# Experts of a two-layer trunk: plain fp32 products on tiles of 32 array columns, with a ring of 1 MB weight pieces

### What is the reference?

```python
def moe_swiglu(h, w_router, w_gate, w_up, w_down):
    t = h.reshape(B * S, Dm)                                  # 256 x 1024
    logits = t @ w_router                                     # 256 x 8
    top_vals, top_idx = lax.top_k(logits, 2)
    top_w = jax.nn.softmax(top_vals, axis=-1)
    gates = jnp.sum(jax.nn.one_hot(top_idx, 8) * top_w[..., None], axis=1)
    for e in range(8):                                        # w_gate, w_up: 1024 x 2816; w_down: 2816 x 1024
        ye = (jax.nn.silu(t @ w_gate[e]) * (t @ w_up[e])) @ w_down[e]
        out = out + gates[:, e:e + 1] * ye
```

### What was edited?

Weights of the experts are no longer split (apart from the first four pieces of expert 0). Each lands as plain fp32 in a ring of sixteen places of 1 MB, laid over the former raw, hi and lo buffers, and is read from there by TensorE. Each product is one plain fp32 product whose stationary operand is 32 token slots wide and whose output is 32 partitions; four of them, at partitions 0, 32, 64 and 96, share one PSUM bank. Slots 0 to 63 (A) take two groups of slots times two halves of the columns; slots 64 to 95 (B) take four quarters of the columns. After expert 0 the experts are sorted by token count on the chip; places 0 to 5 hold 96 slots, places 6 and 7 hold 64. Loads from the second place on read the expert's number from SBUF. Tokens beyond the slots are left to two rounds of the pass behind the output. Gate, up and down of a third of an expert alternate (`CHUNKS = 3`).

```diff
+A_SLOTS, B_SLOTS = 64, 32
+SLOTS = A_SLOTS + B_SLOTS
+CAPS = [SLOTS] * 6 + [A_SLOTS] * 2 + [SLOTS]
+RING = 16
+CHUNKS = 3
...
+    RING_ORDER = [4, 5, 14, 15] + [first_slot(j) for j in range(FIRST_PIECES)] + \
+        [base + first_slot(j) for j in range(FIRST_PIECES) for base in (6, 10)]
+    def width(p, c):
+        if c < 0:
+            return WIDE
+        return 3 * FC if p == 0 or c == CHUNKS - 1 else 4 * FC
...
+            def load_piece(e, p, c, part, i, step=None):
+                n = PIECE[p, c, part, i]
+                slot = piece_ring(p, c, part, i)
...
+                elif n < RING:
+                    first_use(n)
+                else:
+                    sp.wait_ge(ring_used, n - RING + 1)
+                if part == DOWN:
+                    r0 = col0(p, c) + i * FC
+                    sp.dma_start(ring[:, slot, :].rearrange("p (k n) -> p k n", k=2),
+                                 expert_rows(moe_w_down, e)[r0:r0 + FC, :].rearrange("(k p) n -> p k n", p=P)
+                                 ).then_inc(ring_loaded[slot], 16)
+                else:
+                    w, c0 = width(p, c), col0(p, c)
+                    sp.dma_start(ring[:, slot, 0:2 * w].rearrange("p (k n) -> p k n", k=2),
+                                 expert_rows((moe_w_gate, moe_w_up)[part], e)[i * FC:(i + 1) * FC, c0:c0 + w]
+                                 .rearrange("(k p) n -> p k n", p=P)).then_inc(ring_loaded[slot], 16)
...
-            def split_piece(i, q, j):
-                dve.tensor_tensor(flat_piece(lo_gu, slot_at), flat_piece(raw_gu, slot_at),
-                                  flat_piece(hi_gu, slot_at).bitcast(F32), ALU.subtract).then_inc(gu_lo_done, 1)
...
-            def gate_up_piece(i, q, j):
...
-                            last = mm3(ps[:, b + part, :], xh[:, kt, :], xl[:, kt, :], hi[:, at], lo[:, at],
-                                       kt == 0, kt == KT - 1)
+            def gate_up(p, c, part, step=None):
...
+                for k in range(KT):
+                    slot = piece_ring(p, c, part, k // 2)
+                    if k % 2 == 0:
+                        pe.wait_ge(ring_loaded[slot], piece_level(p, c, part, k // 2, step))
+                    weights = ring[:, slot, (k % 2) * w:(k % 2 + 1) * w]
+                    for q in range(4):
+                        h, g = divmod(q, 2)
+                        last = pe.matmul(ps[tile(q), (B_GATE, B_UP)[part], 0:w // 2], xg[:, rows_at, k, tile(g)],
+                                         weights[:, h * w // 2:(h + 1) * w // 2], start=k == 0, stop=k == KT - 1)
+                    if has_b(p):
+                        for q in range(w // FC):
+                            last = pe.matmul(ps[tile(q), (B_GATE_B, B_UP_B)[part], 0:FC], xg[:, rows_at, k, A_SLOTS:SLOTS],
+                                             weights[:, q * FC:(q + 1) * FC], start=k == 0, stop=k == KT - 1)
+                    if k % 2:
+                        last.then_inc(ring_used, 1)
...
+            def down(p, c, step=None):
...
+                for b in range(width(p, c) // P):
...
+                    for q in range(4):
+                        h, g = divmod(q, 2)
+                        at = a_at(p, c, b) + 32 * g
+                        last = pe.matmul(ps[tile(q), B_YA, :], moe_ht[:, at:at + 32], weights[:, h * 512:(h + 1) * 512],
+                                         start=start, stop=stop)
+                    if has_b(p):
+                        at = b_at(p, c, b)
+                        for q in range(4):
+                            last = pe.matmul(ps[tile(q), B_YB, 0:FC], moe_ht[:, at:at + 32], weights[:, q * FC:(q + 1) * FC],
+                                             start=start, stop=stop)
...
+            def experts():
+                for p in range(E):
+                    pe.wait_ge(xg_ready, 2 * (p + 1))
+                    for c in range(CHUNKS):
+                        gate_up(p, c, GATE)
+                        if (p, c) == (0, 0):
+                            find_rows(1, range(1, E))
+                            pick_hidden()
+                        else:
+                            turn_hidden(*before_chunk(p, c))
+                        gate_up(p, c, UP)
+                        if c and p + 1 < E:
+                            turn_picked(p + 1, c - 1)
+                        if (p, c) == (0, 0):
+                            turn_last()
+                            turn_gates()
+                        down(*before_chunk(p, c))
+                turn_hidden(E - 1, CHUNKS - 1)
...
+            def sort_experts():
...
+                link(dve.scalar_tensor_tensor(key[:], counts[:], float(E), key_base[:], ALU.mult, ALU.add))
+                link(dve.tensor_tensor(at_place[:], other(key[:]), own(key[:]), ALU.is_gt))
+                link(dve.tensor_reduce(place[:], at_place[:], AX.X, ALU.add))
+                link(dve.tensor_tensor(at_place[:], other(place[:]), own(slot_iota[:, 0:E]), ALU.is_equal))
+                link(by_place(slot[:], place_slot[:]))
```

More of the change, by code:

```diff
@@ L128, in down_of, with first_slot @@
[L128 to L149, removed]
+    def first_slot(j):
+        return (PIECE0 + j) % 4
@@ new lines, in before_chunk, with a_at, b_at, b_rows @@
+    def before_chunk(p, c):
+        if c:
+            return p, c - 1
+        return (p - 1, CHUNKS - 1) if p else (0, -1)
+    def a_at(p, c, b):
+        if c < 0:
+            return b * SLOTS
+        h, j = divmod(b, width(p, c) // (2 * P))
+        return j * P + h * A_SLOTS
+    def b_at(p, c, b):
+        if c < 0:
+            return b * SLOTS + A_SLOTS
+        q, j = divmod(b, 2)
+        return 512 + j * P + q * B_SLOTS
+    def b_rows(p, c):
+        return slice(0, width(p, c) // FC * B_SLOTS)
@@ new lines, in tile @@
+    def tile(q):
+        return slice(32 * q, 32 * (q + 1))
+    PIECE = {}
+    for p in range(E):
+        for c in range(CHUNKS):
+            for part in (GATE, UP):
+                for i in range(4):
+                    PIECE[p, c, part, i] = len(PIECE)
+            for i in range(width(*before_chunk(p, c)) // FC):
+                PIECE[*before_chunk(p, c), DOWN, i] = len(PIECE)
+    for i in range(3):
+        PIECE[E - 1, CHUNKS - 1, DOWN, i] = len(PIECE)
+    MAIN = len(PIECE)
+    for c in range(CHUNKS):
+        for part in (GATE, UP):
+            for i in range(4):
+                PIECE[OVER, c, part, i] = len(PIECE) - MAIN
+        if c:
+            for i in range(4):
+                PIECE[OVER, c - 1, DOWN, i] = len(PIECE) - MAIN
@@ new lines, in build_trunk, with of_step, piece_number, piece_ring @@
+    for i in range(3):
+        PIECE[OVER, CHUNKS - 1, DOWN, i] = len(PIECE) - MAIN
+    STEP = len(PIECE) - MAIN
+    ROUNDS = 2
+    def of_step(step, each, base):
+        e, n = step
+        return e * each + (n * E * each + base)
+    def piece_number(p, c, part, i, step=None):
+        n = PIECE[p, c, part, i]
+        return n if step is None else of_step(step, STEP, MAIN + n)
+    def piece_ring(p, c, part, i):
+        return RING_ORDER[PIECE[p, c, part, i] % RING]
+    def piece_level(p, c, part, i, step=None):
+        n = PIECE[p, c, part, i]
+        slot = RING_ORDER[n % RING]
+        if slot < 4:
+            earlier = first_level([first_slot(j) for j in range(FIRST_PIECES)].index(slot))
+        else:
+            earlier = 16 * ((NCH + 5 - slot) // 2) if slot < 6 else 0
+        if step is None:
+            return earlier + 16 * (n // RING + 1)
+        fills = MAIN // RING + (n % RING < MAIN % RING)
+        each = STEP // RING + (n % RING < STEP % RING)
+        return of_step(step, 16 * each, earlier + 16 * (fills + n // RING + 1))
@@ new lines, in last_piece, with chunk_of, b_chunk_of @@
+    def last_piece(p, c, part, step=None):
+        i = 3 if part != DOWN else width(p, c) // FC - 1
+        return piece_number(p, c, part, i, step) + 1
+    def chunk_of(p, c, step=None):
+        return p * CHUNKS + c if step is None else of_step(step, CHUNKS, E * CHUNKS + c)
+    B_CHUNKS = sum(has_b(p) for p in range(E)) * CHUNKS
+    def b_chunk_of(p, c, step=None):
+        return p * CHUNKS + c if step is None else of_step(step, CHUNKS, B_CHUNKS + c)
+    Y_STORES = [16 * (6 if has_b(p) else 2) for p in range(E - 1)]
@@ L163, in build_trunk @@
         lead = sb("lead", [P, 96])
+        whole_ring = ExitStack()
+        ring = sb("ring", [P, RING, KT * FC], at=whole_ring)
+        whole_ring.close()
         raw_gu = sb("raw_gu", [P, 2, KT, 2 * FC])
@@ L176, in build_trunk @@
         any_rows = ExitStack()
-        rows = sb("rows", [P, TT, D], at=any_rows)
+        xg = sb("xg", [P, 2, KT, SLOTS], at=any_rows)
         any_rows.close()
-        early_hi = sb("early_hi", [P, TT, D], F32R)
+        rows = sb("rows", [P, TT, D])
+        behind_first = ExitStack()
+        late_rows = sb("late_rows", [P, TT, D], at=behind_first)
+        early_hi = sb("early_hi", [P, TT, D], F32R, at=behind_first)
```

(169 more changed lines are left out.)

828 lines of the change are left out of this document (328 added, 500 removed).

### What does the profiler show before the change?

One profiled execution on the slowest core, in us unless ns is written; L12 is line 12 of the kernel. 1 busy time (PEld: TensorE's weight loads), 2 busy tenths in 40 slices (PEclk: granted clock), 3 DMA queues, 4 the chain that ended last, 5 costly groups with the idle time before them and its releaser, 6 DMA issues.

```text
span 1111.4 us, 14238 instructions
## 1 busy us (share of the span) xinstructions
PE 1100.1 (99%) x5489; PEld 918.7 (83%) x5489; DVE 891.7 (80%) x793; ACT 759.0 (68%) x803; POOL 42.0 (4%) x105
## 2 busy tenths in 40 slices
PE   8999999999999999999999999999999999999997
PEld 8988888888988888888888888888888888888885
DVE  7676454557678898889898989888989898888896
ACT  6766344348665677777777777777777777777775
POOL 4000000000010000000000000000000000000200
PEclk9999999999999999999999999999999999999999
DMA  8486565451475999999999999999999999999983
GB/s 285 155 306 234 188 201 176 151 189 48 172 263 200 407 349 395 370 400 379 365 405 376 374 390 376 390 370 407 372 378 390 367 385 389 379 370 369 412 318 114
DMA packets 174547, 349.11 MB, mean 314 GB/s; under 512 B 9304, under 2 KB 58496, under 8 KB 174480
## 3 DMA queue, kind: packets, MB, share of 16 engines
q1 hardware_dynamic: 169296, 331.65, 81.2%
q0 software_dynamic: 4448, 15.77, 4.0%
q10 hardware_dynamic: 736, 0.80, 0.2%
HBM read 342.41 MB, written 5.77 MB: 313 GB/s over the span
## 4 chain that ended last, share of the span: by engine, by line
PE 91%; DMA 3%; DVE 3%; ACT 1%; issue 1%; SPq 1%; ACTq 0%; DVEq 0%
PE ps L1422 28%; PE ps L1424 28%; PE ps L1423 28%; DMA raw_gu<-in_w_in 2%; PE ps L1913 2%; DMA raw_gu<-in_moe_w_up 1%; DVE lo_gu L2563 1%; PE ps L1976 1%; PE ps L1429 0%; PE ps L1817 0%; PE ps L1596 0%; PE ps L1615 0%; PE ps L1604 0%; ACT hi_gu L1259 0%; SPq L624 0%
## 5 line engine op out<-in xcount | busy, mean ns | idle before, releaser
L2563 DVE TENSOR_TENSOR lo_gu<-raw_gu,hi_gu 128x2048 fp32r<-128x2048 f32 x175 | 393.9, 2290 | 56.0 <-ACT hi_gu L1259 55.9
L1422 PE MATMUL ps<-hi_gu,xt_hi 128*128 128x512 f32 (+1 forms) x1040 | 404.6, 389 | 1.3 <-DVE lo_gu L2156 0.8
L1424 PE MATMUL ps<-hi_gu,xt_lo 128*128 128x512 f32 (+1 forms) x1040 | 397.3, 382 | 0.0
L1423 PE MATMUL ps<-lo_gu,xt_hi 128*128 128x512 f32 (+1 forms) x1040 | 396.5, 381 | 0.0
L1259 ACT CAST hi_gu<-raw_gu 128x2048 fp32r<-128x2048 f32 x176 | 327.8, 1910 | 2.3 <-DMA raw_gu<-in_moe_w_up 2.1
L1271 ACT CAST hi_d<-raw_d 128x1024 fp32r<-128x1024 f32 x172 | 172.3, 1052 | 129.3 <-PE ps L1424 128.3
L1422 PEld LDWEIGHTS ps<-hi_gu,xt_hi 128*128 128x128 f32 x1040 | 195.5, 188 | 39.3 <-issue 1.7
L1424 PEld LDWEIGHTS ps<-hi_gu,xt_lo 128*128 128x128 f32 x1040 | 195.4, 188 | 38.7
L1423 PEld LDWEIGHTS ps<-lo_gu,xt_hi 128*128 128x128 f32 x1040 | 195.8, 188 | 35.5
L2572 DVE TENSOR_TENSOR lo_d<-raw_d,hi_d 128x1024 fp32r<-128x1024 f32 x172 | 202.8, 1220 | 14.6 <-ACT hi_d L1271 14.5
L1422 PE MATMUL ps<-hi_d,ht_hi 128*128 128x512 f32 x424 | 166.6, 393 | 0.2 <-DVE ht_lo L2579 0.2
(11 more groups left out here) (300 smaller groups left out, 841.5 us busy)
## 6 DMA issues: line engine op xcount, KB each, us to landing
raw_gu<-in_moe_w_gate SPq DMA_DIRECT2D x176, 512.0 KB, 5.6
raw_gu<-in_moe_w_up SPq DMA_DIRECT2D x176, 512.0 KB, 6.9
raw_d<-in_moe_w_down SPq DMA_DIRECT2D x88, 1024.0 KB, 7.7
raw_gu<-in_dense_w_gate SPq DMA_DIRECT2D x22, 512.0 KB, 3.9
raw_gu<-in_dense_w_up SPq DMA_DIRECT2D x22, 512.0 KB, 4.9
raw_d<-in_dense_w_down SPq DMA_DIRECT2D x11, 1024.0 KB, 4.9
raw_gu<-in_w_out SPq DMA_DIRECT2D x16, 512.0 KB, 7.8
raw_gu<-in_w_in SPq DMA_DIRECT2D x13, 512.0 KB, 6.6
```

Source lines behind the costliest of these rows:

```text
L1422: pe.matmul(o, a_hi, b_hi, start=first, stop=False)
L1423: pe.matmul(o, a_hi, b_lo, start=False, stop=False)
L1424: return pe.matmul(o, a_lo, b_hi, start=False, stop=last)
L2563: dve.tensor_tensor(flat_piece(lo_gu, slot_at), flat_piece(raw_gu, slot_at), flat_piece(hi_gu, slot_at).bitcast(F32), ALU.subtract).then_i ...
```

### How long did it take before?

| | value |
|---|---|
| time, median of 3 runs | 1112.83 us |
| span of the profiled execution | 1111.4 us |
| TensorE (PE) busy | 1100.1 us, 99% |
| TensorE weight load (PEld) busy | 918.7 us, 83% |
| VectorE (DVE) busy | 891.7 us, 80% |
| ScalarE (ACT) busy | 759.0 us, 68% |
| HBM read / written | 342.41 MB / 5.77 MB, 313 GB/s over the span |
| chain that ended last | PE 91%, DMA 3%, DVE 3% |

### What was predicted before the run?

TensorE was taken to bound the kernel before and DMA after: 269 MB from near 361 us take 664 us, to 1,025 us; some 15 us behind them give 1,040 us, with waits 1,043 us. Range 1,025 to 1,088 us.

### Faster or slower?

The kernel now needs 4.2% less time.

The changed kernel takes 1066.12 us (median of 4 runs, 1064.73 to 1067.70) against 1112.76 us before: a ratio of 0.958, 95% interval 0.957 to 0.959, or 46.6 us less. The profiled execution spans 1065.0 us, where the one before spans 1111.4 us. The forecast was 1,043 us with a range of 1,025 to 1,088.

A forecast was written before the change was run, and what follows sets the result against it.

The forecast's parts named there:

- DMA then becomes the limit of the whole expert stage: Expert stage: with TensorE needing 642 us, DMA sets the pace at 405 GB/s, 664 us for 269 MB.
- the last weights land at 1,025 us: End of the loads: of 277 MB, 8 MB are on chip near 361 us; the other 269 MB take 664 us.
- TensorE sets the pace before: Expert stage of the old kernel: TensorE busy throughout 680 to 880 us, 91 us an expert, 728 us for eight.
- taking the hi/lo split away: Expert weights: the removed split work was off the path; no gain in us was given for it.
- four fp32 column tiles overlap like two: Expert products: four tiles overlap nearly in full, so 1,024 columns cost 1.28 us for 96 slots, 0.85 for 64.
- 88 us for a place of 96 slots: TensorE time of one wide expert, from 1.28 us per 1,024 columns of a k-tile; six such experts counted.
- 57 us for a narrow place: TensorE time of one expert with 64 slots, from 0.85 us per 1,024 columns; two such experts counted.
- the longer rows: Weight loads: rows of 3 to 4 KB may help DMA's rate, which was taken as 405 GB/s.
- 15 us behind the last weights: Kernel's end: last products and the 8 us from final scatter to end, together some 15 us, giving 1,040 us.
- an allowance for waits at the seams: Waits added to the 1,040 us sum, giving 1,043 us.
- The ring's lead: Expert stage: DMA runs 16 MB ahead during wide experts, so narrow ones don't wait for all their bytes.
- The ways to a longer time: Expert stage: tiles overlap only in pairs, 1,630 us; or DMA gives only 380 GB/s, 1,083 us; chance of slower 0.13.

### Why was the prediction right in its direction and range, and too low by 23 us?

The kernel went from 1112.8 to 1066.1 us. The forecast had been 1,043 us: TensorE is the limit before, four narrow fp32 tiles overlap and make it slightly faster, DMA then becomes the limit of the whole expert stage at 405 GB/s, and the last weights land at 1,025 us.

**The main cause.** Nearly all of the gain comes from the two experts with the fewest tokens, which run last and with 64 slots (narrow places) where the first six have 96 (wide places). Before, eight experts took 93.4 us each on TensorE, a bit more than their weights need on the way in (34.6 MB at 417 GB/s are 83 us). Six places of 96 slots now take 90.8 us each. From their end, near 908 us (gate products of the seventh place start at 900.5 us, and six blocks of 1.29 us of the sixth are still to come), to the last down product at 1052.8 us are 144.6 us, where two experts took 186.8 us: 42 us. With 96 slots the same two would have taken 181.6 us, so by this estimate 37 us of the gain are the narrowness itself and a kernel without narrow places would take about 1,103 us; no run has none. At the end of six experts the new kernel is only about 5 us ahead (908.2 against 912.8 us, the end of the last down product before at 1099.6 us less twice 93.4). The tail is 0.4 us longer. Together that is 46.4 us, the difference of the two spans.

**That TensorE sets the pace before: right.** It was busy for all of the 200 us from 680 to 880 us. An expert took 93.4 us and not the 91 us that the forecast worked out from 380 GB/s, a rate that holds the gathers and stores of rows too; the forecast time doesn't rest on it. TensorE set the pace of the new kernel's wide places as well: when half of the weight bytes were left out, they still took 90.8 us each.

**That taking the hi/lo split away is worth nothing by itself: it fits, but was not tried alone.** VectorE fell from 892 to 270 busy us and ScalarE from 759 to 251, and an expert of 96 slots became 2.6 us shorter. At one cycle a column, three passes of fp32r over 1,024 columns of a k-tile for 128 slots are 3,072 cycles; plain fp32 on four overlapping tiles for 96 slots is the same 3,072. At 2.4 GHz these are 1.28 us; the old products took 1.36 us for them (six at 0.227 us), the new ones 1.29 us.

**That four fp32 column tiles overlap like two: right.** The trace before had only pairs of tiles. After, 64 records that would need 27.3 us one by one took 6.98 us, 3.9 times faster. The Trainium skill, in "TensorE: Matmul & The Clock Gate", section "Measured speedup vs the span model", gives a measured 2.38 times for three column tiles at 512 columns. By estimate from that figure this is 0.79 a tile. This trace has 3.9 times for four in a steady stream of plain fp32, 0.98 a tile; no stretch of it has one pack of three alone.

**88 us for a place of 96 slots: too low by 3 us.** It was the products' cycles alone (86 us) with 2 us for everything else. A step of 1,024 columns takes 1.29 us and not 1.28, and the transposes of the hidden rows and of the next expert's tokens, some 0.5 to 0.8 us each time, were counted too low. Five places make that 14 us, and the first place took 88 us where 80 were forecast (below): 22 us together. The 57 us for a narrow place were 59.8 us for the same reason.

**That DMA then becomes the limit of the whole expert stage: the step that failed.** At 90.8 us against 83 us for the weights, TensorE stays the limit for six of eight experts. The loads waited for a place in the ring for 352 of the 440 us from 460 to 900 us, and DMA ran at 388 to 396 GB/s because no more was asked of it. It could have given more: with seven places made narrow it gave 416 GB/s from 560 to 960 us, and the kernel took 1039.5 us. The forecast let 405 GB/s run over the whole stage and the ring take up the difference. By its own terms that holds: with 88 us a place and 80 us for the first, the six take 520 us, in which 405 GB/s bring 211 MB to the 8 MB already there, 11 MB more than the 208 MB of six experts, so the ring is never full. With 90.8 against 83 us a ring of 16 pieces is full early (the loads already waited for places for 66 of the 80 us from 380 to 460 us) and then passes TensorE's pace on. DMA runs free of TensorE only in the last two places, where it gave 415 to 419 GB/s, more than the 405 assumed, and TensorE waits for it only from 979.6 us on. The forecast took 405 because a stretch of 3 us with a gather or a store ran at 345 GB/s and one without at 419. But from 498 to 501 us, with neither, the kernel before moved only 261 GB/s, and with a gather and a store in every place the kernel with seven narrow places moved 416 GB/s over 400 us. Whether the longer rows help was not tried. The weights came in between 361 us and the last wait for them at 1,043 us: 269 MB in 682 us are 394 GB/s on average, 18 us more than the 664 us forecast.

**15 us behind the last weights: 22 us.** From the last wait at 1043.2 us there follow 1.9 us of products, the transposes and the products that add the early rows up to 1047.4 us, three down pieces of 5.4 us, and 12.2 us from there to the end. 18 and 7 us are 25 us, of which the forecast had 3 us as an allowance for waits at the seams; the other 22 us are what the span of 1065.0 us is above 1,043 us.

**The ring's lead: right in kind.** With twelve pieces in place of sixteen the kernel took 1075.1 us, 9.0 us more; four pieces at 417 GB/s are 10 us.

**The ways to a longer time did not happen:** four tiles overlapped and not only pairs (1,630 us by the forecast), and DMA gave 416 to 419 GB/s where it was the limit and not 380 (1,083 us).

**What a narrow place is worth** depends on how many there are: with one the kernel takes 1072.9 us, with two 1066.1, with seven 1039.5 (there the tokens beyond 64 slots are left out). The first takes 40 us off the kernel before, together with all else that the change does. As TensorE never waits for weights in it, 31 us of the 40 are its own by estimate (90.8 less 59.8). The second takes off 7 us though it saves 31 us of TensorE time, the next five 5 us each. Each of these moves its stretch from TensorE's 90.8 us to what DMA needs, some 85 us from store to store with seven narrow places, gathers and stores included.

**Open:** in the first place the kernel lost ground. By the same account, six places minus five spacings, the first took 88.2 us (from 366.1 us) where it took 79.8 us (from 365.9 us). The products that find the rows (1.7 us) and pick the hidden rows (1.9 us) moved into this stretch; before, they ran ahead of it. In their old place TensorE now idles, from 358.2 to 362.1 us, until the gathered rows land, and its clock is at half for some us behind that, until about 368 us, so some 1 us of it falls into the first place. And all gate and up weights of this place come in chunks of 768 columns, which use three of four tiles for the third group of slots: 48 steps of 1.08 us are 52 us, where the same columns in steps of 1,024 at 1.29 us would take 46 us (an estimate). No run takes these apart.

### What carries over to other kernels?

Where one engine is a few per cent ahead of another, making the first faster moves the limit to the second at once, and only in the stretches in which it really became faster: work out the stage piece by piece, with the larger of the two times for each, and let the buffer between them carry over no more than it holds. A busy share near 1 of the DMA engines doesn't say that DMA is the limit. How much the issuing queue waits for free buffers tells more: 80% of the time where TensorE was the limit, 19% in 400 us where DMA was (seven narrow places), 6% at the end of the changed kernel. A few such waits don't exclude DMA, so look at the consumer's waits as well. Before counting on cheaper passes, count cycles per slot and column: three fp32r passes over 128 slots and one plain fp32 product over 96 cost the same.

### What did the hardware show that was not expected?

DMA share stood at 1.01 to 1.03 both when loads waited for TensorE (388 GB/s) and when TensorE waited for loads (419 GB/s); only with half of the bytes left out did it fall to 0.66.

One core alone moved 416 GB/s for 400 us, nearly all of it loads from HBM, in the kernel with seven narrow places. The Trainium skill, in "DMA: Bandwidth & Descriptors", section "Where 436 GB/s comes from", has the HBM side bind at about 358 GB/s for transfers between HBM and SBUF and the fabric at 435, and sets beside them a measurement of 425 GB/s for 16 MB. For this program on one core the measurement lies well above the first figure and near the other two, and it decides.

The clock fell behind the wait for the gathered rows. The windows of the changed kernel around the start of the experts:

```profile
358.00:361.00 3.00, 0.23 (x2) 0.00 (x0) 0.00 (x0) 0.00 (x0) 0.00 (x0) 1.00 1.03 326
361.00:364.00 3.00, 1.91 (x10) 1.85 (x11) 0.00 (x0) 0.84 (x2) 0.00 (x0) 0.59 1.02 397
364.00:367.00 3.00, 3.00 (x14) 1.60 (x15) 0.12 (x1) 0.71 (x2) 0.00 (x0) 0.50 0.93 374
367.00:370.00 3.00, 3.00 (x35) 1.19 (x28) 1.74 (x7) 0.00 (x0) 0.00 (x0) 0.77 0.89 281
370.00:373.00 3.00, 3.00 (x45) 1.43 (x42) 0.00 (x0) 0.00 (x0) 0.00 (x0) 1.00 1.03 411
```

TensorE idled for 3.9 us, ran at 1.2 GHz (0.50) from about 362 us, and was back at 2.4 GHz before 370 us. The Trainium skill, in "TensorE: Matmul & The Clock Gate", section "What's actually happening", says that the throttled clock is the default and activity releases it; the trace agrees, as the clock came back while TensorE worked.

The waits for weights can cost the clock too. At 999.6 us, in the last place of the changed kernel, a wait of 1.95 us was followed by some 3 us at 1.2 GHz, in which 16 records took 3.42 us and not 1.92 (timeline, then a window):

```profile
999.58 3.42 PE L2001 MATMUL ps<-ring,xg 128*32 128x512 f32 x16 [1.95 <-DMA ring<-in_moe_w_up]
...
1000.00:1001.00 1.00, 1.00 (x8) 0.22 (x4) 0.00 (x0) 0.00 (x0) 0.00 (x0) 0.50 1.01 418
```

In the kernel with seven narrow places the clock stayed at 1.00 from 560 to 960 us, where TensorE was busy 78% of the time, though three waits in it were 2.01 to 2.14 us long. Ahead of that stretch and behind it, it fell behind waits of 2.04 us (0.83 from 540 to 550 us) and 2.38 us (0.66 from 970 to 980 us). So a wait of 2 us sometimes cost the clock and sometimes not; no run tells what decides it.
